# Reciprocal softmax sums: spread over partitions by products on TensorE, or by a store to DRAM and a load back

## The chip, the cores and the metric

The kernel runs on the 8 cores of one Trainium2 chip, every core with the same program and its own slice of the tokens; no core waits for another. The metric is the device time in microseconds of the slowest core. In the views PE is TensorE (PEld its weight loads), DVE is VectorE, ACT is ScalarE, POOL is GpSimd and SP is SyncE, which only issues transfers here.

## The reference, cut to what matters

One encoder layer over two sequences of 1024 tokens, width 1024: a pooling mixer and an attention side by side, an output projection, a gated feed-forward layer and a gated embedding. The change lies in the attention alone:

```python
s = jnp.einsum('bqkgd,bskd->bkgqs', qblk, k, preferred_element_type=jnp.float32) * scale
p = jax.nn.softmax(s, axis=-1).astype(v.dtype)
return jnp.einsum('bkgqs,bskd->bqkgd', p, v)
```

There are 8 query heads of 64 features on 2 key heads. Each core holds 256 query tokens (two tiles of 128). The kernel weighs the values with exponentials that are not yet divided, and multiplies the finished outputs by the reciprocal of each row's sum.

## The kernel before, in words

Every large product is made in three products of rounded parts (`TERMS`: high by high, low by high, high by low). The weights come in 1024-column chunks through a ring of five buffers (`raw`): SP loads a chunk when the low part of the chunk five places earlier has been split (`chunk`, L297 to L303), ACT rounds it into `whi` (`round_chunk`, L783), and DVE or POOL takes the rest into `wlo` (L1038, L1354). Four chunks of the output projection (`out` 1 to 4 in this stage) are rounded and split by POOL alone.

The attention runs in 16 steps of one head and one query tile (`NSTEP`), four steps to a group (`GROUP`; four groups, numbered n, `NGRP`). In step s PE turns the exponentials of step s in two halves (`turn_p`, L508), makes the scores of step s+2 (`scores`, L486), and two eighths of the weighted values of the group before (`weigh`, L518), so that a group's output is complete a group later. ACT makes the exponentials and their sums (`exp`, L889) and copies the turned halves out; DVE takes the row maxima and the low parts (L1203). The order of every engine's work is written out by hand, with semaphores in between.

What happens to the sums of group n:

- DVE takes `rinv`, the reciprocals of 128 tokens by 4 heads, with tokens on partitions, at the end of step 4n+3 (L1216). It waits first until the reciprocals of the group before have been read.
- The outputs have features on partitions and tokens in the free direction, so each reciprocal is wanted in 64 partitions. POOL copies `rinv` out over 64 columns for each head (`scales`, L1416, into `rspread`), and PE turns this with two float products against the identity into PSUM (`spread`, L550); these products stand in PE's order in steps 9 and 13, and behind the first and the second chunk of the output projection.
- ACT moves half of the output across partitions (`cross`, L897), DVE adds it (`attended`, L1179, which signals `o_added`) and multiplies `oturn` by the spread reciprocals in PSUM (`attended_scaled`, L1187, which signals `o_scaled`).
- POOL rounds and splits the scaled output into `mix` (`attended`, L1424, which signals `o_lo`); the output projection reads it on PE (L614 to L640). Chunk 4 there waits for `o_lo` of group 2, and the second token tile of chunk 6 for that of group 3, the last.

SP's order around it, written by hand: chunk `out` 5, a row of gains (`gain_mix`), chunks `out` 6, `out` 7, `proj` 0 and `gate` 0, then a wait for the last weighted values and the core's own tokens (`x1`), then chunks `up` 0 and on (L344 to L358). POOL's order is at L1431 to L1457, PE's at L561 to L640.

Of the kernel before, what the change touches and what calls it, by code (L numbers as in the profile page):

```python
# [19 lines left out]
F32 = mybir.dt.float32  # L20
# [93 lines left out]
def encoder_layer(nc, xt, weights, xown_d, ptok_d, poolw_d, rope_d, gains_d, mask_d, counts_d, ident_d,  # L114
                  cols_d, rows_d, y):
    top = ExitStack()
    with top:
# [3 lines left out]
        def sb(stack, name, shape, dt=F32):  # L121
# [25 lines left out]
        rinv = sb(top, "rinv", [P, GROUP])  # L147
        rspread = sb(top, "rspread", [P, 2 * GROUP, HD])
        spare = sb(top, "spare", [P, 4])
# [83 lines left out]
            "set_up", "one_row", "warm", "u_out", "m_lo", "pw_hi", "pw_lo", "pool_done", "mixp_out", "mixp_lo",  # L233
            "score_done", "max_done", "exp_done", "p_turned", "p_hi", "p_lo", "pv_done", "rinv_ready", "rinv_done", "spread_done",
            "o_crossed", "o_added", "o_scaled", "o_lo", "pt_lo", "mix_done", "m_sq", "gain_in", "rows_in", "x_turned",
# [53 lines left out]
        def _(sp):  # L289
# [75 lines left out]
        def _(pe):  # L365
# [152 lines left out]
            def weigh(n, tiles):  # L518

                g = n % NKV  # L520
                pe.wait_ge(S["p_lo"], 2 * GROUP * (n + 1))
                if n == 0 and tiles[0] == 0:
                    pe.wait_ge(S["v_lo"], 1)
                    pe.wait_ge(S["q_stored"], 4)
                elif tiles[0] == 0:
                    pe.wait_ge(S["mixp_out"], n + 1)
                    if n >= 2:
                        pe.wait_ge(S["o_scaled"], n - 1)
                for kt in tiles:
                    for e in range(2):  # L530
                        last = mm(ps[:, out_bank(n), :], values[:, kt, g].rearrange("p a d -> p (a d)"),
                                  pt[:, (n + 1) % 2, e, kt, :], kt == 0 and e == 0, kt == KT - 1 and e == 1)
                if tiles[-1] == KT - 1:
                    last.then_inc(S["pv_done"], 1)

            def pooled(g):
                pe.wait_ge(S["m_lo"], g + 1)
                pe.wait_ge(S["pw_lo"], 1)

                if g:  # L540
                    pe.wait_ge(S["mixp_out"], g)
                else:
                    pe.wait_ge(S["u_out"], 4)
                if g >= 2:
                    pe.wait_ge(S["o_scaled"], g - 1)
# [4 lines left out]
            def spread(n):  # L550
# [15 lines left out]
            for s in range(NSTEP):  # L566
# [13 lines left out]
                if s >= GROUP:  # L580
                    weigh(s // GROUP - 1, (2 * (s % GROUP), 2 * (s % GROUP) + 1))
                if s % GROUP == 1 and s > 2 * GROUP:
                    spread(s // GROUP - 2)

# [10 lines left out]
            def turn_tokens(n, i, half):  # L595

                pe.wait_ge(S["x1_ready"], 4 * n + 2 * i + half + 1)
                if i:

                    if n:  # L600
                        pe.wait_ge(S["xg_lo"], 2 * KT + half + 1)
                elif n:
                    pe.wait_ge(S["gu_done"], NJ)
                    pe.wait_ge(S["rffn_ready"], 1)
                else:
                    pe.wait_ge(S["o_scaled"], NGRP)
                for j in range(4):
# [6 lines left out]
            for k in range(KT):  # L614
# [14 lines left out]
                if k == 0:  # L629
                    spread(NGRP - 2)  # L630
                    weigh(NGRP - 1, range(KT))
                elif k == 1:
                    spread(NGRP - 1)
            for k in LATE[0:2]:
# [395 lines left out]
        def _(dve):  # L1030
# [155 lines left out]

            def attended_scaled(n):  # L1187
                dve.wait_ge(S["spread_done"], n + 1)
                dve.wait_ge(S["o_added"], n + 1)
# [7 lines left out]
            for s in range(NSTEP):  # L1197
                if s == 3:
                    channels(3)
                for half in range(2):  # L1200
# [4 lines left out]
                    if half == 0 and s + 2 < NSTEP:  # L1205
                        row_max(s + 2)
                    if half == 0 and s % GROUP == 2 and s > 2 * GROUP:
                        attended_scaled(s // GROUP - 2)
                if s % GROUP == 0 and s > GROUP:
                    attended(s // GROUP - 2)  # L1210
                g = s // GROUP
                if s % GROUP == 3:

                    if g:
                        dve.wait_ge(S["rinv_done"], g)
                    V.reciprocal(rinv[:], rowsum[:, GROUP * g:GROUP * (g + 1)]).then_inc(S["rinv_ready"], 1)  # L1216
            for n in (NGRP - 2, NGRP - 1):
                attended(n)
                attended_scaled(n)

# [118 lines left out]
        def _(pool):  # L1339
# [75 lines left out]

            def scales(g):  # L1416

                pool.wait_ge(S["rinv_ready"], g + 1)
                if g >= 2:
                    pool.wait_ge(S["spread_done"], g - 1)  # L1420
# [15 lines left out]
            mixed(0)  # L1436
            scales(0)
            pool.wait_ge(S["late_in"], 16)
# [3 lines left out]
            mixed(1)  # L1442
            scales(1)
            rest_of_chunk(AT[("out", 2)])
# [3 lines left out]
            mixed(2)  # L1448
            scales(2)
            attended(1)  # L1450
            rest_of_chunk(AT[("out", 4)])
            scales(3)
            mixed(3)
# [63 lines left out]
def build(shapes):  # L1517
    nc = bass.Bass("TRN2", target_bir_lowering=False, dynamic_dma_scratch_size=4096)
    args = {k: nc.dram_tensor("in_" + k, s, F32, kind="ExternalInput").ap() for k, s in shapes.items()}
    y = nc.dram_tensor("y", (NQT, P, D), F32, kind="ExternalOutput").ap()  # L1520
    encoder_layer(nc, **args, y=y)
    return nc
# [38 lines left out]
```

## Time and profile before

| what | value |
|---|---|
| time before, median of 2 runs | 390.75 us (374.79 to 406.72) |
| profiled execution, its own time | 358.27 us |
| span of the profiled execution, slowest core | 356.7 us |
| spans of the 8 cores | 354.0 to 356.7 us |
| granted TensorE clock, by core | 0.994 to 1.000 of full speed |
| PE, DVE, ACT, POOL busy | 97%, 63%, 57%, 55% of the span |

The profile is one execution on the slowest core, and times of rows count from the start of its span. A row of the timeline gives start, length, engine, line and operation, with "x" and a count where like instructions were merged, and in brackets the idle time of the engine ahead of it and what ended that. The attention runs from about 72 to 109.5 us, the output projection from 109.5 to 137 us, the feed-forward layer after it.

### The profile page before, as it was taken

Reading aid. Unit: us, or ns where it says so; the run is one execution under the profiler, and the core shown is the slowest. Engines: PE = TensorE matmul, PEld = TensorE weight load, DVE = VectorE, ACT = ScalarE, POOL = GpSimd, SP = SyncE. Lnnn points to the kernel's source line nnn. Section 1 sums busy time; section 2 is a strip of 40 time slices with the busy share of each in tenths; the row PEclk is TensorE's granted clock in tenths of the full one; section 3 lists DMA queues with packets and bytes.
Section 4 is the critical chain, followed back from the end, with each engine's and each line's share of the span. In section 5 each row is a group of like instructions: output and inputs, shape, how many; then the busy total and the mean of one; then the engine's idle time right before and its main releaser. Section 6 shows DMA issues by size and latency. Waiting matters only on the chain.

```text
span 356.7 us, 7095 instructions; the slowest of 8 cores (354.0 to 356.7 us)
## 1 busy us (share of the span) xinstructions
PE 346.9 (97%) x2307; PEld 313.4 (88%) x2307; DVE 226.0 (63%) x289; ACT 203.2 (57%) x317; POOL 195.8 (55%) x173
## 2 busy tenths in 40 slices
PE   7799999999999999999999999999999999999995
PEld 7799899988777887999999999999999999987785
DVE  1598878898983548858664555545545444647834
ACT  3787458788782467875455444544445445467621
POOL 0036875988889300199798665566666666050000
PEclk9989999999999999999999999999999999999999
DMA  5999625622303583437568656676665666663103
GB/s 150 284 293 302 197 63 133 222 88 62 118 2 117 179 234 121 117 122 231 185 210 261 237 178 184 192 214 182 191 207 189 181 192 207 184 186 121 59 2 118
DMA packets 18071, 59.86 MB, mean 168 GB/s; under 512 B 2162, under 2 KB 3314, under 8 KB 17908
## 3 DMA queue, kind: packets, MB, share of 16 engines
q1 hardware_dynamic: 17460, 58.88, 53.3%
q10 hardware_dynamic: 576, 0.53, 0.8%
q8 instruction: 20, 0.33, 0.4%
q14 instruction: 15, 0.12, 0.2%
HBM read 57.31 MB, written 1.05 MB: 164 GB/s over the span
## 4 chain that ended last, share of the span: by engine, by line
PE 93%; DMA 4%; ACT 1%; issue 1%; DVE 0%; SPq 0%; ACTq 0%; DVEq 0%
PE ps L370 87%; PE ps L376 6%; DMA xr<-in_xt 4%; ACT prob L894 1%; ACT h L777 0%; DVE pt L1203 0%; ACT pt L777 0%; DVE gained L1329 0%; DVE yout L1331 0%; SPq L306 0%; ACT gained L1027 0%; ACT qt L777 0%; DVEq L1330 0%; DVEq L1328 0%; DVEq L1201 0%
## 5 line engine op out<-in xcount | busy, mean ns | idle before, releaser
L1354 POOL TENSOR_TENSOR wlo<-raw,whi 128x512 fp32r<-128x512 f32 x108 | 149.8, 1412 | 91.3 <-ACT whi L777 90.6
L777 ACT ACTIVATE whi<-raw 128x1024 fp32r<-128x1024 f32 (+2 forms) x91 | 93.2, 1037 | 57.3 <-PE ps L370 53.9
L370 PE MATMUL ps<-xg,whi 128*128 128x256 f32 x704 | 88.8, 278 | 0.0
L370 PEld LDWEIGHTS ps<-xg,whi 128*128 128x128 f32 x704 | 85.6, 188 | 2.2 <-issue 0.2
L1038 DVE TENSOR_TENSOR wlo<-raw,whi 128x1024 fp32r<-128x1024 f32 x38 | 52.0, 1375 | 46.4 <-ACT whi L777 46.3
L370 PE MATMUL ps<-whi,ff_hl 128*128 128x512 f32 x176 | 58.2, 392 | 0.0
L370 PE MATMUL ps<-xg,wlo 128*128 128x256 f32 x352 | 47.2, 276 | 0.0
L370 PEld LDWEIGHTS ps<-xg,wlo 128*128 128x128 f32 x352 | 43.3, 188 | 0.0
L1303 DVE TENSOR_TENSOR ff<-sil,gu 128x256 f32<-128x256 f32 x22 | 27.6, 1253 | 17.5 <-ACT sil L997 17.5
L370 PEld LDWEIGHTS ps<-whi,ff_hl 128*128 128x128 f32 x176 | 33.1, 188 | 6.1
L370 PE MATMUL ps<-wlo,ff_hl 128*128 128x512 f32 x88 | 34.5, 392 | 0.0
L370 PE MATMUL ps<-whi,h 128*128 128x256 f32 (+1 forms) x160 | 29.2, 315 | 2.5 <-ACT h L777 2.5
L777 ACT ACTIVATE ff_hl<-ff 128x256 fp32r<-128x256 f32 x22 | 9.2, 419 | 33.2 <-DVE ff L1303 33.2
L370 PEld LDWEIGHTS ps<-whi,h 128*128 128x128 f32 x160 | 23.2, 199 | 4.2 <-issue 3.0
L1203 DVE TENSOR_TENSOR pt<-ps,pt 128x512 fp32r<-128x512 f32 x32 | 22.0, 687 | 6.1 <-ACT pt L777 5.9
L1306 DVE TENSOR_TENSOR ff_hl<-ff,ff_hl 128x256 fp32r<-128x256 f32 x22 | 16.1, 731 | 14.8 <-ACT ff_hl L777 14.8
L777 ACT ACTIVATE pt<-ps 128x512 fp32r<-128x512 f32 x32 | 19.2, 599 | 8.2 <-PE ps L376 8.0
L376 PE MATMUL ps<-ident,prob 128*128 128x128 f32 x128 | 19.4, 274 | 1.7 <-DVE pt L1203 1.2
L370 PE MATMUL ps<-whi,mix 128*128 128x512 f32 x64 | 21.0, 397 | 0.0
L370 PE MATMUL ps<-whi,xg 128*128 128x512 f32 (+1 forms) x80 | 21.0, 347 | 0.0
L376 PEld LDWEIGHTS ps<-ident,prob 128*128 128x128 f32 x128 | 15.0, 140 | 6.5 <-issue 4.3
L1176 DVE TENSOR_REDUCE negmax<-ps 128x1 f32<-128x1024 f32 x16 | 19.4, 1215 | 0.5 <-PE ps L370 0.5
(153 smaller groups left out, 507.0 us busy)
## 6 DMA issues: line engine op xcount, KB each, us to landing
raw<-in_weights SPq DMA_DIRECT2D x93, 512.0 KB, 4.3
xr<-in_xt SPq DMA_DIRECT2D x6, 512.0 KB, 8.4
keys<-keys SPq DMA_DIRECT2D x4, 256.0 KB, 4.1
x<-in_xown_d SPq DMA_DIRECT2D x1, 1024.0 KB, 5.6
xr<-in_xt SPq DMA_DIRECT2D x3, 256.0 KB, 7.2
y<-yout SPq DMA_DIRECT2D x3, 256.0 KB, 2.0
counts<-in_counts_d SPq DMA_DIRECT2D x1, 512.0 KB, 4.9
gain_mix<-in_rows_d SPq DMA_DIRECT2D x1, 512.0 KB, 3.4
```

What stands on the lines that cost most here:

```text
L370: return nc.tensor.matmul(out, lhs, rhs, start=start, stop=stop, skip_group_check=True)
L376: return nc.tensor.transpose(out, src, ident[:])
L777: copy = lambda out, src, **k: nc.scalar.activation(out, src, ACT.Copy, **k)
L894: nc.scalar.activation(prob[:, s % 2, :], pair(2 * (s % 2)), ACT.Exp, bias=negmax[:, s:s + 1], accum_out=rowsum[:, s:s + 1]).then_inc(S["e ...
L1038: V.tensor_tensor(wlo[:, c % RING], raw[:, c % RING], f(whi[:, c % RING]), ALU.subtract)\
L1176: V.tensor_reduce(negmax[:, s:s + 1], pair(2 * (s % 2)), AX.X, ALU.max, negate=True)\
L1203: V.tensor_tensor(pt[:, at[0], 1, at[1], at[2]], ps[:, 4 + half, :].rearrange("p (k n) -> p k n", k=4), f(pt[:, at[0], 0, at[1], at[2]]), ...
L1303: V.tensor_tensor(ff[:, j % 2], sil[:, j % 2], gu[:, j % 2, TOK:], ALU.mult).then_inc(S["ff_done"], 1)
L1306: V.tensor_tensor(ff_hl[:, j % (LAG + 1), 1], ff[:, j % 2], f(ff_hl[:, j % (LAG + 1), 0]), ALU.subtract)\
L1354: last = G.tensor_tensor(wlo[:, c % RING, at], raw[:, c % RING, at], f(whi[:, c % RING, at]), ALU.subtract)
```

## The change

The reciprocals go from SBUF to a scratch in DRAM, laid out head by token, and come back over 64 partitions for each head; GpSimd multiplies the outputs by them. The products with the identity, the copies ahead of them and the multiplication on VectorE are gone. TensorE's waits for the scaled outputs (where an output bank is taken again) become waits for the added ones. The cores compute the same thing.

```diff
-        rspread = sb(top, "rspread", [P, 2 * GROUP, HD])
+        rspread = sb(top, "rspread", [P, 2, 2, P])
...
-            for c in range(AT[("out", 6)], AT[("gate", 0)] + 1):
-                chunk(c)
+            def reciprocals(n):
+                sp.wait_ge(S["rinv_ready"], n + 1)
+                sp.dma_start(recips[n].rearrange("h t -> t h"), rinv[:], allow_slow_non_contiguous=True).then_inc(S["rinv_out"], 16)
+                sp.wait_ge(S["rinv_out"], 16 * (n + 1))
+                if n >= 2:
+                    sp.wait_ge(S["o_scaled"], n - 1)
+                for e in range(2):
+                    sp.dma_start(rspread[e * HD:(e + 1) * HD, n % 2],
+                                 recips[n].rearrange("(two e) t -> e two t", e=2)[e].unsqueeze(0).to_broadcast([HD, 2, P]))\
+                        .then_inc(S["rinv_in"], 16)
+
+            reciprocals(0)
+            chunk(AT[("out", 6)])
+            reciprocals(1)
+            chunk(AT[("out", 7)])
+            reciprocals(2)
+            chunk(AT[("proj", 0)])
+            reciprocals(3)
+            chunk(AT[("gate", 0)])
...
     weigh (PE, n >= 2), pooled (PE, g >= 2), turn_tokens (PE):
-                        pe.wait_ge(S["o_scaled"], n - 1)
+                        pe.wait_ge(S["o_added"], n - 1)
...
     spread (PE): the function and its four calls are removed
-                pe.wait_ge(S["rinv_done"], n + 1)
-                pe.wait_ge(S["o_added"], n + 1)
-                for two in range(2):
-                    at = n * GROUP + 2 * two
-                    last = mm(ps[:, out_bank(n), 256 + two * P:256 + (two + 1) * P],
-                              rspread[:, at % (2 * GROUP):at % (2 * GROUP) + 2].rearrange("p h d -> p (h d)"), ident[:], True, True)
-                last.then_inc(S["spread_done"], 1)
...
     attended_scaled (DVE): the function and its four calls are removed
-                V.tensor_tensor(oturn[:], oturn[:], ps[:, out_bank(n), 256:512].rearrange("p (t n) -> p t n", t=2), ALU.mult)\
-                    .then_inc(S["o_scaled"], 1)
...
     the reciprocal (DVE):
-                        dve.wait_ge(S["rinv_done"], g)
+                        dve.wait_ge(S["rinv_out"], 16 * g)
                     V.reciprocal(rinv[:], rowsum[:, GROUP * g:GROUP * (g + 1)]).then_inc(S["rinv_ready"], 1)
...
     scales (POOL): the function and its four calls are removed
-                G.tensor_copy(rspread[:, g % 2 * GROUP:(g % 2 + 1) * GROUP],
-                              rinv[:].unsqueeze(2).to_broadcast([P, GROUP, HD])).then_inc(S["rinv_done"], 1)
...
     attended (POOL):
+                pool.wait_ge(S["o_added"], n + 1)
+                pool.wait_ge(S["rinv_in"], 32 * (n + 1))
+                G.tensor_tensor(oturn[:], oturn[:], rspread[:, n % 2], ALU.mult).then_inc(S["o_scaled"], 1)
                 pool.wait_ge(S["o_scaled"], n + 1)
                 split(mix[:, 0, at[0], at[1]], mix[:, 1, at[0], at[1]], oturn[:]).then_inc(S["o_lo"], 1)
...
+    recips = nc.dram_tensor("recips", (NGRP, GROUP, P), F32, kind="Internal").ap()
```

## Rows read from the trace of the kernel before

**Rows 1.** The page: busy time of each engine; the transfer engines in 40 slices.

```profile
PE 346.9 (97%) x2307; PEld 313.4 (88%) x2307; DVE 226.0 (63%) x289; ACT 203.2 (57%) x317; POOL 195.8 (55%) x173
...
DMA  5999625622303583437568656676665666663103
```

**Rows 2.** The chain of waits by time: start, length, what.

```profile
90.54 1.37 PE ps L370 x8
...
101.21 0.94 PE ps L370 x4
...
104.99 0.91 ACT prob L894
...
108.25 26.65 PE ps L370 x121
```

**Rows 3.** All instructions on the tile rspread.

```profile
L370 PE MATMUL ps<-ident,rspread x16: 270/274/275, 91.3 to 119.5; 128*128 128x128 f32 x16
L1421 POOL COPY rspread<-rinv x4: 396/398/400, 78.1 to 113.1; 128x256 f32<-128x256 f32 x4
```

**Rows 4.** PE in order of time, where the output projection runs.

```profile
112.28 0.61 PE L370 MATMUL ps<-ident,rspread 128*128 128x128 f32 x4
112.64 3.92 PE L370 MATMUL ps<-pt,values 128*128 128x512 f32 x16
...
133.12 0.62 PE L370 MATMUL ps<-whi,mix 128*128 128x512 f32 x2
```

**Rows 5.** ACT in order of time: two late copies of the attention, rounding of gate 0.

```profile
92.44 0.60 ACT L777 ACTIVATE pt<-ps 128x512 fp32r<-128x512 f32 x1 [0.98 <-PE ps L376]
...
104.50 0.60 ACT L777 ACTIVATE pt<-ps 128x512 fp32r<-128x512 f32 x1 [0.70 <-PE ps L376]
...
128.12 1.06 ACT L777 ACTIVATE whi<-raw 128x1024 fp32r<-128x1024 f32 x1 [1.69 <-PE ps L370]
```

**Rows 6.** DVE in order of time.

```profile
98.25 0.17 DVE L1216 RECIPROCAL rinv<-rowsum 128x4 f32<-128x4 f32 x1
99.33 0.69 DVE L1203 TENSOR_TENSOR pt<-ps,pt 128x512 fp32r<-128x512 f32 x1 [0.91 <-ACT pt L777]
...
109.65 0.17 DVE L1216 RECIPROCAL rinv<-rowsum 128x4 f32<-128x4 f32 x1
...
118.08 0.43 DVE L1185 TENSOR_TENSOR oturn<-ps,crossed 64x256 f32<-64x256 f32 x1
```

**Rows 7.** All instructions of line 1190.

```profile
L1190 DVE TENSOR_TENSOR oturn<-oturn,ps x4: 410/416/422, 94.9 to 119.9; 128x256 f32<-128x256 f32 x4
```

**Rows 8.** POOL in order of time.

```profile
99.94 0.73 POOL L1401 TENSOR_TENSOR pooled_in<-win,counts 128x256 f32<-128x256 f32 x1 [0.20 <-POOL win L1395]
...
120.50 1.26 POOL L1409 CAST mix<-oturn 128x256 fp32r<-128x256 f32 x1 [4.59 <-DVE oturn L1190]
121.90 1.53 POOL L1410 TENSOR_TENSOR mix<-oturn,mix 128x256 fp32r<-128x256 f32 x1
```

**Rows 9.** SP in order of time: chunks out 6, out 7 and gate 0, then x1.

```profile
89.70 0.33 SPq L303 DMA_DIRECT2D raw<-in_weights  x1
...
94.94 0.33 SPq L303 DMA_DIRECT2D raw<-in_weights  x1
...
113.20 0.33 SPq L303 DMA_DIRECT2D raw<-in_weights  x1
...
116.67 0.33 SPq L350 DMA_DIRECT2D x<-in_xown_d  x1
```

**Rows 10.** The page on transfers: a queue, and issues with KB each and us to landing.

```profile
q10 hardware_dynamic: 576, 0.53, 0.8%
...
raw<-in_weights SPq DMA_DIRECT2D x93, 512.0 KB, 4.3
...
y<-yout SPq DMA_DIRECT2D x3, 256.0 KB, 2.0
...
ptok<-in_ptok_d SPq DMA_DIRECT2D x1, 256.0 KB, 3.0
```

More of the change, by code:

```diff
@@ L114, in encoder_layer @@
 def encoder_layer(nc, xt, weights, xown_d, ptok_d, poolw_d, rope_d, gains_d, mask_d, counts_d, ident_d,
-                  cols_d, rows_d, y):
+                  cols_d, rows_d, recips, y):
     top = ExitStack()
@@ L233, in encoder_layer @@
             "set_up", "one_row", "warm", "u_out", "m_lo", "pw_hi", "pw_lo", "pool_done", "mixp_out", "mixp_lo",
-            "score_done", "max_done", "exp_done", "p_turned", "p_hi", "p_lo", "pv_done", "rinv_ready", "rinv_done", "spread_done",
+            "score_done", "max_done", "exp_done", "p_turned", "p_hi", "p_lo", "pv_done", "rinv_ready", "rinv_out", "rinv_in",
             "o_crossed", "o_added", "o_scaled", "o_lo", "pt_lo", "mix_done", "m_sq", "gain_in", "rows_in", "x_turned",
@@ L544, in pooled @@
                 if g >= 2:
-                    pe.wait_ge(S["o_scaled"], g - 1)
+                    pe.wait_ge(S["o_added"], g - 1)
                 for m, (a, b) in enumerate(TERMS):
@@ L548, in pooled @@
                 last.then_inc(S["pool_done"], 1)
-            def spread(n):
-                pe.wait_ge(S["rinv_done"], n + 1)
-                pe.wait_ge(S["o_added"], n + 1)
-                for two in range(2):
-                    at = n * GROUP + 2 * two
-                    last = mm(ps[:, out_bank(n), 256 + two * P:256 + (two + 1) * P],
-                              rspread[:, at % (2 * GROUP):at % (2 * GROUP) + 2].rearrange("p h d -> p (h d)"), ident[:], True, True)
-                last.then_inc(S["spread_done"], 1)
             for order in ((0,), (1,)):
@@ L581, in _ @@
                     weigh(s // GROUP - 1, (2 * (s % GROUP), 2 * (s % GROUP) + 1))
-                if s % GROUP == 1 and s > 2 * GROUP:
-                    spread(s // GROUP - 2)
             def tokens(c, i, src, first, final, halves=(0, 1), done=None):
@@ L605, in turn_tokens @@
                 else:
-                    pe.wait_ge(S["o_scaled"], NGRP)
+                    pe.wait_ge(S["o_added"], NGRP)
                 for j in range(4):
@@ L629, in _ @@
                 if k == 0:
-                    spread(NGRP - 2)
                     weigh(NGRP - 1, range(KT))
-                elif k == 1:
-                    spread(NGRP - 1)
             for k in LATE[0:2]:
@@ L1185, in attended @@
                 V.tensor_tensor(oturn[HD:P], o[HD:P, :, 1, :], crossed[HD:P], ALU.add).then_inc(S["o_added"], 1)
-            def attended_scaled(n):
-                dve.wait_ge(S["spread_done"], n + 1)
-                dve.wait_ge(S["o_added"], n + 1)
-                V.tensor_tensor(oturn[:], oturn[:], ps[:, out_bank(n), 256:512].rearrange("p (t n) -> p t n", t=2), ALU.mult)\
-                    .then_inc(S["o_scaled"], 1)
             row_max(0)
@@ L1206, in _ @@
                         row_max(s + 2)
-                    if half == 0 and s % GROUP == 2 and s > 2 * GROUP:
-                        attended_scaled(s // GROUP - 2)
                 if s % GROUP == 0 and s > GROUP:
@@ L1218, in _ @@
                 attended(n)
-                attended_scaled(n)
             def take(n, i, half):
@@ L1436, in _ @@
             mixed(0)
-            scales(0)
             pool.wait_ge(S["late_in"], 16)
@@ L1442, in _ @@
             mixed(1)
-            scales(1)
             rest_of_chunk(AT[("out", 2)])
@@ L1448, in _ @@
             mixed(2)
-            scales(2)
             attended(1)
             rest_of_chunk(AT[("out", 4)])
-            scales(3)
             mixed(3)
@@ L1520, in build @@
     y = nc.dram_tensor("y", (NQT, P, D), F32, kind="ExternalOutput").ap()
-    encoder_layer(nc, **args, y=y)
+    recips = nc.dram_tensor("recips", (NGRP, GROUP, P), F32, kind="Internal").ap()
+    encoder_layer(nc, **args, recips=recips, y=y)
     return nc
```

4 lines of the change are left out of this document (removed).

## The prediction, made before the changed kernel ran

> **What bounds the kernel now.** I read the page first: PE is busy 97% of the span, and DVE, ACT and POOL are busy between 55% and 63% [rows 1]. An average over stages says little about one edit, so I went to the chain of waits in order of time. Where the change lies, from 86 to 137 us, the chain runs along PE's own instructions nearly without a break; its longest piece is 26.65 us of PE alone, from 108.25 to 134.9 us, and that holds the last quarter of the attention's weighing and nearly all of the output projection [rows 2]. So in this stretch a PE instruction taken away is time taken away, and work of another engine counts only when PE waits for it. The reader is to see in the same rows that PE's piece in step 9 is longer (1.37 us, 8 products) than an ordinary one (0.94 us, 4 products): the difference is the spread of a group.
>
> **The change part by part.**
>
> *PE: four spreads go.* Each spread is two float products, in the trace four records of about 274 ns that overlap one another, 16 in all [rows 3]. A record's length is not its price, as products are pipelined. In the loop the price is the difference of the two pieces, 1.37 - 0.94 = 0.43 us [rows 2]. In the output projection the next product begins 112.64 - 112.28 = 0.36 us after the spread began [rows 4]. Two spreads of either kind: 2 x 0.43 + 2 x 0.36 = 1.58 us, all on PE. In the loop something else could be late next: ACT, which copies turned halves. Behind the two spreads of the loop it sat idle for 0.98 and 0.70 us waiting for PE [rows 5], so it can follow when PE comes 0.43 us earlier. I take the full 1.6 us. The bounds: 0.7 us if only the two in the projection count, and at most 3.3 us if DVE's saved work (next part) came on top.
>
> *DVE: four products go.* 4 x 0.416 = 1.7 us [rows 7]. DVE sat idle 0.91 us before one copy of step 11, waiting for ACT [rows 6], and PE's chain passes over it; I count nothing for the likeliest case and the whole 1.7 us in the upper bound.
>
> *POOL: four copies of 0.40 us go* [rows 3], *four products of 128x256 come.* The nearest row is POOL's product of the same shape, 0.73 us [rows 8]. Between an instruction and one that waits for its result POOL lies idle 0.2 us [rows 8], so the net is 4 x (0.93 - 0.40) = 2.1 us more work. The cover is large: after the attention's last split POOL waited 4.59 us for the last outputs [rows 8]. What it then delivers, the last `o_lo`, was ready at 121.90 + 1.53 = 123.43 us and is needed by PE for the second tile of chunk 6, which is the second product of the row at 133.12 [rows 4], that is at 133.35 us: 9.9 us of cover. In the new order the last outputs are added at 118.08 + 0.43 = 118.5 us [rows 6], 0.36 us earlier by the spread that went ahead of them; product, copy and split of 0.93 + 1.26 + 0.14 + 1.53 = 3.9 us, at the lengths these two had beside DVE [rows 8], end near 122.0 us. That is earlier than before, since the spread products and DVE's product no longer stand between.
>
> The row bears on a rule of the Trainium skill that speaks against this edit: "GPSIMD Engine Reference", section 4.1 on engine selection, has two-input elementwise work take about twice as long on GpSimd as on VectorE and advises VectorE. The trace has 0.73 us on POOL against 0.416 us on DVE for this shape, a factor of 1.75, so it agrees. With the cover above, neither factor changes the sum.
>
> *The reciprocals go to DRAM and back.* Before, no such transfer exists, so its cost is bounded. A store of 256 KB landed 2.0 us after its issue, a load of 256 KB 3.0 us [rows 10]. The store here is 2 KB, but in 512 pieces of 4 bytes, as tokens lie in partitions here and side by side there. The nearest price of a small packet is queue q10: 0.8% of 16 engines over 356.7 us for 576 packets is 0.079 us for each [rows 10]. The page's row of transfer engines reaches 9 tenths of all 16 while only tiles of 128 partitions were loaded [rows 1], so such a transfer spreads over all of them: 512 / 16 x 0.079 = 2.5 us, and the store 2.0 + 2.5 = 4.5 us. The bounds are 2.0 us (pieces cost nothing) and 2.0 + 40.4 = 42 us (all 512 through one engine). I take 4.5, as the spread over 16 is what the rows show. The two loads are 128 pieces of 512 bytes together; 3.0 us holds.
>
> *What waits for that, and what is queued behind.* SP now stands still from the issue of each store to its landing. (1) DVE's third reciprocal, due at 98.25 us, waits for the second store. SP issues that behind chunk `out` 6 (89.70 us) [rows 9], at 90.1; by its median a chunk lands 4.3 us after its issue [rows 10], so the store begins to move by 94.0 at the latest and with the 2.5 us of its pieces lands near 96.5: 1.7 us to spare, and behind the reciprocal DVE lay idle another 0.91 us [rows 6]. This is the tightest place. Queued behind that instruction on DVE are the low parts of the exponentials, which PE waits for. (2) The last group: its reciprocals are ready at 109.65 + 0.17 = 109.8 us [rows 6]; store until 114.5, loads until 117.9, just ahead of the last outputs at 118.1; the need at 133.35 leaves 12 us more. (3) The chunks: `out` 7 goes out near 97.3 instead of 94.94, `gate` 0 near 115.2 instead of 113.20 [rows 9]. ACT rounds `gate` 0 at 128.12 us [rows 5], so with 4.3 us to land there are 8 us to spare. The tokens `x1` still wait for the last weighted values, at 116.67 us [rows 9]. All of it is hidden: 0.
>
> *The waits that moved from `o_scaled` to `o_added`* come earlier by construction; PE did not wait at either in the long piece [rows 2], so they bring 0.
>
> **The sum.** The profiled execution took 358.27 us, its span 356.7 and 1.6 around it. 358.27 - 1.6 = 356.7 us, 0.4% less. The median of the two runs shown, 390.75 us, lies 32.5 us above the profiled execution, and the two differ by 32 us among themselves; no row of the profile explains that, and the sum makes no difference to it. The forecast is for an execution like the profiled one. One like the median would be at 390.75 - 1.6 = 389.2 us.
>
> **The rivals.**
>
> *The store is slow.* One mechanism: 512 pieces of 4 bytes take much longer than 32 packets on each engine would, SP stands still for it, and DVE's next reciprocal waits. It decides from a store of about 7 us on, where the 2.6 us of case (1) are used up. Say 12 us (the pieces on four engines: 128 x 0.079 = 10.1, plus 2.0). Then the second store lands near 103.5 (90.1, 1.4 for what remains of the chunk ahead, 12) against 99.2: 4.3 us lost. The third is issued at 104.9, lands at 118.3 against 109.65 + 4.3 = 114.0: 4.3 us more. The fourth lands near 132.8, its loads at 136, the last `o_lo` near 140 against 133.35 + 8.6 = 142: in time; `gate` 0 is about 1 us late. In all 9.6 us lost, 1.6 won: 358.27 + 8 = 366.3 us. For it: no row shows a store of such pieces. Against it: the packets of rows 10, and a chunk of the same count of partitions lands in 4.3 us. The Trainium skill bears on it: "DMA: Bandwidth & Descriptors", rules for kernel authors, has a strided last dimension become one descriptor for each element and advises against it; no row here shows it.
>
> *Only part is won.* The loop is held by ACT and DVE together, not by PE; then the two spreads in it bring nothing and the time is 358.27 - 0.7 = 357.6 us. For it: from 104.99 us the chain does pass through ACT's exponentials [rows 2]. Against: the idle times in rows 5.
>
> *More is won.* DVE's 1.7 us count too: 358.27 - 3.3 = 355.0 us. For it: the same passage of the chain. Against: DVE waits for ACT there.
>
> **How the numbers follow.** Forecast 0.60, only part 0.12, more 0.10, slow store 0.14; 0.04 for something not seen. About 2% (7 us) is what a measurement of this kernel can tell from no change. The first three cases are all within it; of the slow store the larger half is beyond, as 12 us already cost 2.2%. Faster by over 2% would need four times what the edit frees: 0.08, mostly for the unexplained spread of the runs. So faster 0.08, same 0.78, slower 0.14. The likeliest case's own range is 354.5 to 358.5 us. The whole range has at its low end the case of more (355.0) and a slowest core as quick as the quickest of this execution (354.0 of span against 356.7): 355.0 - 2.7 = 352.3, taken as 352. Its high end takes in the slow store at 366 and, as nothing says that the next runs will not lie where the two shown lay, the median less 1.6: 389.2, taken as 390.
>
> **What would show it.** Right: no product on `rspread` on PE, the chain along PE from 107 to about 133 us without a break, POOL's four products near 0.73 us, stores landing in 2 to 6 us. Wrong: DVE idle before its third or fourth reciprocal, or PE waiting for a low part there; SP issuing `gate` 0 after 123 us; stores over 7 us; POOL waiting for the loads beyond 130 us.

## The result, and the profile after

| | before | after |
|---|---|---|
| median | 360.39 us (356.62 to 406.72, 10 runs) | 405.72 us (402.88 to 410.31, 11 runs) |
| profiled execution, its span | 358.27, 356.7 us | 404.86, 403.0 us |
| spans of the 8 cores | 354.0 to 356.7 us | 394.1 to 403.0 us |

The changed kernel is slower: the ratio is 1.128, 95% interval 1.122 to 1.133. The forecast was 356.7 us, and the measured time lies beyond its range. In some executions of every kernel here one die or both run at a lower clock and take longer, which is where the two times shown before the prediction and the medians of some 374 us below come from; the ratios leave such executions out.

The page of the kernel after: busy time, granted clock, transfer engines, the shares of the chain of waits, and POOL's new products.

```profile
PE 354.8 (88%) x2291; PEld 318.5 (79%) x2291; DVE 224.6 (56%) x285; ACT 202.7 (50%) x317; POOL 196.5 (49%) x173
PE   7799999961928949079999999999999999999996
PEclk9999999995888988689999999999999999999999
DMA  6898445311203040694466766746565564663302
PE 65%; DMA 24%; POOL 4%; issue 2%; SPq 2%; ACT 2%; DVE 1%; POOLq 0%; DVEq 0%; ACTq 0%
L1415 POOL TENSOR_TENSOR oturn<-oturn,rspread 128x256 f32<-128x256 f32 x4 | 2.9, 725 | 54.7 <-DMA rspread<-recips 54.7
```

PE lost 16 instructions, the spreads, and has gaps between slices 9 and 18 of 40; before, it was busy 97% of the span [rows 1]. In several of these slices the transfer engines are idle too, and still transfers carry 24% of the chain. That is the sign of a latency, not of a bandwidth. POOL's products take 0.725 us each, as priced from [rows 8].

The chain by time says which transfers they are (start, length, what).

```profile
79.10 18.27 DMA recips<-rinv
...
100.80 17.86 DMA recips<-rinv
...
120.66 22.43 DMA recips<-rinv
...
145.16 18.29 DMA recips<-rinv
...
164.90 6.04 DMA raw<-in_weights
...
183.65 186.09 PE ps L389 x1320
```

Four stores of 2 KB each take 18 to 22 us, one behind the other, from 79.10 to 163.58 us. Behind them comes chunk `gate` 0, which ACT must round before the feed-forward layer. The 1320 products of that layer begin at 183.65 us. In the same view of the kernel before (first an early run of 238 products, whose end serves as a mark below, then the layer):

```profile
16.29 35.20 PE ps L370 x238
...
141.59 181.84 PE ps L370 x1320
```

The 42.1 us between the two starts are the loss, and this core's products took 4.2 us more (186.09 against 181.84; the other cores of this execution show 181.8 to 182.2, and why this one does not is open).

SP in order of time:

```profile
97.43 1.29 SPq L356 DMA_DIRECT2D rspread<-recips  x2
98.83 1.45 SPq L303 DMA_DIRECT2D raw<-in_weights  x1
...
120.04 0.53 SPq L303 DMA_DIRECT2D raw<-in_weights  x1
120.66 0.38 SPq L351 DMA_DIRECT2D recips<-rinv  x1
143.21 1.23 SPq L356 DMA_DIRECT2D rspread<-recips  x2
...
164.90 0.52 SPq L303 DMA_DIRECT2D raw<-in_weights  x1
165.52 0.38 SPq L369 DMA_DIRECT2D x<-in_xown_d  x1
```

Chunk `out` 6 goes out at 98.83 instead of 89.70, `out` 7 at 120.04 instead of 94.94, `gate` 0 at 164.90 instead of 113.20 [rows 9]. SP is a list read in order; whatever stands behind its wait for a store is late by the store.

What the other engines wait for (engine, line, what; total us, times, longest):

```profile
POOL oturn L1415 <- DMA rspread<-recips: 54.7, 4, 19.2
...
DVE rinv L1211 <- DMA recips<-rinv: 33.5, 3, 12.7
...
ACT whi L780 <- DMA raw<-in_weights: 27.0, 5, 20.6
```

DVE's 33.5 us are the waits of the second, third and fourth reciprocals for the store before, since `rinv` has one buffer. In order of time DVE shows what stands behind such a wait:

```profile
97.46 0.18 DVE L1211 RECIPROCAL rinv<-rowsum 128x4 f32<-128x4 f32 x1 [12.31 <-DMA recips<-rinv]
97.94 0.69 DVE L1200 TENSOR_TENSOR pt<-ps,pt 128x512 fp32r<-128x512 f32 x1 [0.30 <-issue]
...
118.75 0.18 DVE L1211 RECIPROCAL rinv<-rowsum 128x4 f32<-128x4 f32 x1 [8.42 <-DMA recips<-rinv]
```

The low parts (L1200) come right after, and PE waits for them: of the 12.31 us of DVE, 11.81 show up as idle time of PE:

```profile
98.77 1.09 PE L395 MATMUL ps<-ident,prob 128*128 128x128 f32 x4 [11.81 <-DVE pt L1200]
99.51 2.05 PE L389 MATMUL ps<-keys,qt 128*128 128x512 f32 x4
```

The second row is the four products of the scores, which take 1.17 us in this view of the kernel before. Windows around that wait show why (from:to, length, busy time of PE, PEld, DVE, ACT, POOL, granted clock, share of transfer engines, GB/s):

```profile
79.00:83.00 4.00, 4.00 (x26) 3.40 (x25) 3.03 (x5) 3.47 (x7) 3.17 (x6) 1.00 0.52 134
83.00:97.00 14.00, 3.96 (x23) 2.96 (x21) 2.15 (x3) 4.14 (x9) 8.93 (x10) 0.75 0.00 1
97.40:104.00 6.60, 5.23 (x19) 4.38 (x20) 5.87 (x9) 2.29 (x4) 0.49 (x1) 0.53 0.65 101
```

After the idle stretch the granted clock is 0.53 on average, that is near the lower of TensorE's two levels, 1.2 of 2.4 GHz. The same rows show the store from inside: issued at 79.10 us, its packets are past the transfer engines by 83 us, and then those engines lie at 0.00 until it is reported at 97.4. So the time is not in passing 512 packets, of which the prediction had made its price; it is in what comes after them, ahead of the report.

### The profile page after: what moved, and what is told of

The parts are those of the page before. It is cut to its first block, busy times and chain, and to the rows that moved or that the text cites. A ratio compares the mean times of both kernels' runs of the same rounds, so it can differ in the third digit from the quotient of the medians.

```text
span 403.0 us, 7067 instructions; the slowest of 8 cores (394.1 to 403.0 us)
## 1 busy us (share of the span) xinstructions
PE 354.8 (88%) x2291; PEld 318.5 (79%) x2291; DVE 224.6 (56%) x285; ACT 202.7 (50%) x317; POOL 196.5 (49%) x173
## 2 busy tenths in 40 slices
DMA packets 21335, 60.39 MB, mean 150 GB/s; under 512 B 4402, under 2 KB 6578, under 8 KB 21172
## 4 chain that ended last, share of the span: by engine, by line
PE 65%; DMA 24%; POOL 4%; issue 2%; SPq 2%; ACT 2%; DVE 1%; POOLq 0%; DVEq 0%; ACTq 0%
PE ps L389 63%; DMA recips<-rinv 19%; DMA xr<-in_xt 3%; PE ps L395 2%; DMA raw<-in_weights 1%; SPq L356 1%; POOL wlo L1348 1%; SPq L303 1%; POOL pooled_in L1396 0%; POOL pooled_in L1395 0%; POOL ptok_hl L1404 0%; ACT L975 0%; ACT L884 0%; POOL win L1384 0%; ACT h L780 0%
## 5 line engine op out<-in xcount | busy, mean ns | idle before, releaser
L389 PE MATMUL ps<-xg,whi 128*128 128x256 f32 x704 | 91.2, 282 | 0.0
L389 PEld LDWEIGHTS ps<-xg,whi 128*128 128x128 f32 x704 | 87.7, 189 | 2.1 <-issue 0.2
L1041 DVE TENSOR_TENSOR wlo<-raw,whi 128x1024 fp32r<-128x1024 f32 x38 | 50.6, 1342 | 61.0 <-ACT whi L780 60.9
L389 PE MATMUL ps<-xg,wlo 128*128 128x256 f32 x352 | 48.7, 281 | 0.0
L389 PEld LDWEIGHTS ps<-xg,wlo 128*128 128x128 f32 x352 | 44.7, 189 | 0.0
L395 PE MATMUL ps<-ident,prob 128*128 128x128 f32 x128 | 21.1, 292 | 20.5 <-DVE pt L1200 19.6
L389 PE MATMUL ps<-whi,mix 128*128 128x512 f32 x64 | 23.7, 439 | 16.5 <-POOL mix L1404 16.5
L395 PEld LDWEIGHTS ps<-ident,prob 128*128 128x128 f32 x128 | 16.5, 151 | 25.9 <-issue 23.2
L1415 POOL TENSOR_TENSOR oturn<-oturn,rspread 128x256 f32<-128x256 f32 x4 | 2.9, 725 | 54.7 <-DMA rspread<-recips 54.7
L389 PEld LDWEIGHTS ps<-whi,mix 128*128 128x128 f32 x64 | 13.5, 211 | 20.2 <-issue 17.3
L1200 DVE TENSOR_TENSOR pt<-ps,pt 128x512 fp32r<-128x512 f32 x32 | 22.0, 688 | 8.0 <-ACT pt L780 7.7
```

Source lines behind the costliest of these rows:

```text
L389: return nc.tensor.matmul(out, lhs, rhs, start=start, stop=stop, skip_group_check=True)
L395: return nc.tensor.transpose(out, src, ident[:])
L1041: V.tensor_tensor(wlo[:, c % RING], raw[:, c % RING], f(whi[:, c % RING]), ALU.subtract)\
L1200: V.tensor_tensor(pt[:, at[0], 1, at[1], at[2]], ps[:, 4 + half, :].rearrange("p (k n) -> p k n", k=4), f(pt[:, at[0], 0, at[1], at[2]]), ...
L1415: G.tensor_tensor(oturn[:], oturn[:], rspread[:, n % 2], ALU.mult).then_inc(S["o_scaled"], 1)
```

## The experiments

All but three start from the kernel after. In those that load an input instead of the scratch, the outputs are scaled by numbers of that input. Times stand beside those of the kernel before on the same chip: 374.75 us for the first four, 356.82 us for the next four, 374.62 us for the next four, 358.75 us for the last four. "Landing" is the time from the issue of a store to that of the loads behind it, or the trace's own number.

**Without the store.** Is the store the whole loss? (SP waits for the loads of the group before instead.)

```diff
-sp.dma_start(recips[n].rearrange("h t -> t h"), rinv[:], ...).then_inc(S["rinv_out"], 16)
-sp.wait_ge(S["rinv_out"], 16 * (n + 1))
-dve.wait_ge(S["rinv_out"], 16 * g)
-recips[n].rearrange("(two e) t -> e two t", e=2)[e]
+rows_d[0, 0:GROUP, 0:P].rearrange("(two e) t -> e two t", e=2)[e]
```

> Leaves out the store to DRAM and the waits for it; the loads bring four rows of an input of the same shape, so the outputs are scaled by other numbers. Theory A (the store's landing is the whole loss, and the prediction's other terms hold: PE 1.6 us won, POOL's products and the loads hidden): 1.6 us under the kernel before, ratio 0.993 to 0.998. Rival B (the products on POOL, the loads or the moved waits cost something of their own): ratio 1.00 or more, with PE waiting for the low part of the last outputs or POOL for the loads behind 130 us.

373.23 us (356.16 to 376.89) against 374.75 (363.68 to 377.33): the two overlap too widely to tell 1.6 us. So the stretches decide. The profiled execution took 356.16 us, its span 354.3. The chain by time:

```profile
16.69 33.67 PE ps L389 x238
...
106.47 25.63 PE ps L389 x113
...
138.88 182.14 PE ps L389 x1320
```

From the end of the first row (50.36 us) to the feed-forward layer it is 88.52 us. The same stretch of the kernel before goes from 51.49 to 141.59, 90.10 us. So 1.58 us are won here and 1.50 on core 0 (88.54 against 90.04), the size of the prediction's term for PE, and PE's long piece is again unbroken (before it was 26.65 us with 121 products [rows 2]). So the whole loss comes from the store and the waits for it.

**Half the pieces.** Is it the number of pieces?

```diff
-sp.dma_start(recips[n]..., rinv[:], ...)
+sp.dma_start(recips[n, 0:2]..., rinv[:, 0:2], ...)
```

> Stores two of the four heads, 256 pieces of 4 bytes in place of 512, and loads these two twice, so half of the heads are scaled by another head's sums. The store lands after 18.3 us with 512 pieces. Theory A1 (each piece costs a fixed time behind the packets): 2.0 + 16.3 / 2 = 10.2 us to land, and the time about 405 - 4 x 8.1 = 373 us. Rival A2 (a fixed latency of such a store, whatever its count): still 18 us and 405 us.

404.72 us. 256 pieces land in 9.3 to 21.8 us, as 512 did (9.9 to 23.0). The number does not set it.

**Pieces 512 bytes apart.** Is it where they lie?

```diff
-recips = nc.dram_tensor("recips", (NGRP, GROUP, P), F32, ...)
+recips = nc.dram_tensor("recips", (NGRP, GROUP, P, 128), F32, ...)
-sp.dma_start(recips[n].rearrange("h t -> t h"), rinv[:], ...)
+sp.dma_start(recips[n, :, :, 0].rearrange("h t -> t h"), rinv[:], ...)
```

> Stores the same 512 pieces of 4 bytes, but 512 bytes apart in a wider scratch; the loads bring rows of an input, so the outputs are scaled by other numbers. Theory A1a (the pieces wait for one another because 16 or more lie in the same small stretch of memory): lands in 4 to 6 us, and the time is within 1% of the kernel before. Rival A1b (each piece costs its time wherever it lies): still 18 us to land and about 405 us.

Two runs took 373.36 and 376.39 us. The same 512 pieces of 4 bytes land in 1.8 to 4.1 us; cores 1 and 4, with a granted clock of 0.998 and 1.000, have spans of 352.6 and 352.7 us. So neither number nor size alone costs much; that the pieces lie side by side in DRAM does, as nothing else of the store was changed.

**The kernel before with the four stores,** for which nobody waits until the end. `rinv` got four buffers for this.

```diff
+sp.wait_ge(S["rinv_ready"], n + 1)
+sp.dma_start(recips[n].rearrange("h t -> t h"), rinv[:, GROUP * n:GROUP * (n + 1)], ...)
```

> The kernel before, with the four stores of 512 pieces added at the places where the change has them; nothing waits for them until the very end and nothing reads them. Theory C (a store of pieces keeps nothing but its own completion: the 14 us with idle transfer engines are latency): within 0.5% of the kernel before, the chunk issued behind a store lands in its usual 4 to 6 us. Rival D (the pieces block the engines' queues): the chunks behind the stores land 14 us late or more, and gate 0 and x1 come late; 5 to 15 us slower than before.

390.51 us (388.40 to 416.67). On cores 0 to 3 of the profiled execution, with a granted clock of 0.985 to 0.994, the spans are 366.0 to 372.5 us, against 354.1 to 354.6 of the same cores before. The theory that only the waits cost is false: the store also holds up what is queued behind it. On core 0, three chunks issued behind the stores took 12.9 to 19.8 us to land (3.9 to 4.0 in the same stretch of that core before) and the tokens `x1` 22.7 (6.2 before). The window 109.5 to 135 us of that core, first here and then in the kernel before (columns as above), has transfer engines busier while they move less:

```profile
109.50:135.00 25.50, 21.84 (x96) 17.34 (x95) 9.01 (x13) 9.22 (x14) 5.17 (x7) 1.00 0.93 96
109.50:135.00 25.50, 25.34 (x120) 20.71 (x119) 11.85 (x16) 11.87 (x21) 6.72 (x9) 1.00 0.57 165
```

Part of this kernel's time is another effect, found below: its feed-forward products took 187.4 us, as `rinv` is wider.

**Reciprocals turned on DVE first,** so that tokens lie side by side before the store (`rinv` and `rturn` are 128x32 here, and SP also waits for the loads of the group before):

```diff
+V.transpose(rturn[:], rinv[:])
-sp.dma_start(recips[n].rearrange("h t -> t h"), rinv[:], ...)
+for b in range(0, P, 32):
+    sp.dma_start(recips[n, :, b:b + 32], rturn[b:b + GROUP, :])
```

> The changed kernel with one thing more: DVE turns the reciprocals in blocks of 32 before the store, so that it writes 16 pieces of 128 bytes (four transfers of four partitions) in place of 512 of 4 bytes; the values are the reference's. Theory A1a (many small pieces in one stretch of memory wait for one another; the rest of the change is as predicted): the four stores land 4 to 5 us after the first is issued, DVE has 4 x 0.3 us more, PE 1.6 us less; ratio 0.993 to 1.000. Rival E (any store under 512 bytes a piece is slow, or any round trip through DRAM comes too late here): stores of 10 us and more, ratio above 1.03.

363.07 us (361.58 to 363.87) against 356.82, ratio 1.0148 (1.0107 to 1.0188). The 16 pieces of 128 bytes land 2.3 to 4.3 us after the first issue, and the feed-forward layer begins at 140.55 us on the slowest core. But its 1320 products take 186.65 to 187.66 us on all 8 cores, not 181.84. The store is cured, and something else costs 5.5 us.

**Four buffers of `rinv`,** so that DVE never waits for a store:

```diff
-dve.wait_ge(S["rinv_out"], 16 * g)
-rinv = sb(top, "rinv", [P, GROUP])
+rinv = sb(top, "rinv", [P, NSTEP])
-V.reciprocal(rinv[:], ...)
+V.reciprocal(rinv[:, GROUP * g:GROUP * (g + 1)], ...)
```

> The changed kernel with four buffers for the reciprocals, so that DVE no longer waits for a store before it makes the next ones. Theory F (SP's own order sets the end: four stores of 18 us one behind the other, with the loads and chunks between, from 79 to 165 us; DVE's waits lie inside that): within 1% of the changed kernel, near 400 us, DVE's three waits of 33.5 us in all gone and PE waiting longer for the last low parts and for gate 0. Rival G (the waits on DVE are the loss, as the slow-store case of the prediction had it): 33 us less, near 372 us.

399.5 us (one run; the kernel after has 405.72). DVE's waits are gone, and SP's four stores still follow one another. 6 us are won, and some 11 would be if the feed-forward products, 187.43 us here, had stayed at 182. So the chain on SP, not DVE's waits, carries most of the loss.

**Pieces 64 bytes apart,** the edit of the pieces 512 bytes apart with (NGRP, GROUP, P, 16).

> As the store with pieces 512 bytes apart, but 64 bytes apart, 512 pieces of 4 bytes over 32 KB; the loads bring rows of an input. With 512 bytes the store landed in 2 to 4 us, with none in 10 to 23. Theory H (it is pieces within one 64-byte stretch that wait for one another): 2 to 5 us, as with 512. Rival I (the stretch is larger): 8 us or more.

360.24 us, landings of 1.8 to 4.2 us. 64 bytes are as good as 512: first stores take 3.2 to 4.1 us over the cores, with 512 bytes 3.3 to 4.1.

**Pieces of 16 bytes without gaps:** `recips` is (NGRP, P, GROUP), tokens by heads, four of them in 64 bytes.

```diff
-sp.dma_start(recips[n].rearrange("h t -> t h"), rinv[:], ...)
+sp.dma_start(recips[n], rinv[:])
```

> The reciprocals of one token side by side: 128 pieces of 16 bytes, without a gap, in 2 KB; the loads bring rows of an input. A cost for each piece (16.3 us for 512) gives 2 + 4.1 = 6 us to land. If what counts is how many pieces lie in one 64-byte stretch (four in place of sixteen) it is also 6 us; if the stretch is 512 bytes (32 in place of 128) 6 us as well; a fixed latency of any gapless store of small pieces gives 10 to 20 us.

355.68 us, landings of 1.7 to 4.4 us, less than the 6 expected by every account of a price for each piece: first stores, at 3.0 to 4.4 us, cost no more than spaced ones.

**Is the slow feed-forward layer of the turned kernel a state of that chip?** The same kernel, and the kernel before, once more on another chip.

> The version with turned reciprocals once more, on whatever chip comes. Its first run began the feed-forward layer 1.0 us earlier than the kernel before, and then needed 187.66 us for the same 1320 products there that took 181.84 before, with the same instructions. Theory J (that longer stretch is no part of this kernel; it came with that load of the program or that chip): about 182 us for the stretch, ratio 0.993 to 1.000. Rival K (something of this version, the round trip through DRAM or its transfers, makes the later products slower): again 186 to 188 us and a ratio near 1.015.

> The kernel before, unchanged, as if it were a change: what two loads of one program differ by. Theory J: the ratio lies within 0.5% of 1, or off it by as much as 1.5% where one of the two loads has the long stretch. Rival K: the stretch of 1320 products takes 181.8 to 182.2 us on all cores and the ratio is within 0.3% of 1.

362.94 us (361.29 to 379.88) against 374.62 (357.43 to 378.21); the second run of the kernel before gave 375.24, so times decide nothing here. But the layer's products took 186.65 to 187.67 us again on all cores, and in the kernel before 181.85 to 182.15 on the four cores of the die at full clock. It belongs to the kernel.

**`gate` 0 ahead of the last store:**

```diff
-reciprocals(3)
 chunk(AT[("gate", 0)])
+reciprocals(3)
```

> The changed kernel with chunk gate 0 loaded ahead of the last store in place of behind it. In the changed kernel the last low part of the outputs was ready at 171.7 us, gate 0 landed at 170.9 and was rounded ahead of the roots, and the first turn of the next stage began at 177.1. Theory F (SP's chain of four stores sets the end; gate 0 adds only what ACT has still to do behind it): 3 to 5 us less, near 401 us, with the chain now ending in the loads of the last reciprocals. Rival (the late low parts alone set the end): within 1 us of the changed kernel.

400.97 us against 405.72. The layer begins at 176.5 to 181.4 us over the cores instead of 178.8 to 184.3: most of the way is still the four stores, now with the last outputs behind the fourth.

**Half the tokens:** 64 partitions, 256 pieces, packed as closely.

```diff
-sp.dma_start(recips[n].rearrange("h t -> t h"), rinv[:], ...)
+sp.dma_start(recips[n, :, 0:HD].rearrange("h t -> t h"), rinv[0:HD, :], ...)
```

> Stores half of the tokens, 256 pieces of 4 bytes as in the run with two heads, but as four stretches of 256 bytes in place of two of 512; the loads bring rows of an input. With two heads the store still took 9 to 22 us, so the count of pieces is not what sets it. Theory L (a fixed time for every gapless store of 4-byte pieces, set by the sixteen pieces that share 64 bytes): 10 to 20 us again. Rival M (the pieces of one row of 512 bytes go one after the other, rows beside each other): about half, 6 to 10 us.

394.78 us, landings of 9.0 to 17.7 us. First stores take 9.6, 9.1 and 8.95 us on cores 1, 3 and 6, and about 15.5 on the others. The pieces fill only 256 of every 512 bytes here, and that does not halve the landing.

**The turned kernel with later tiles moved back:** an unused 16-byte tile behind `rturn`, so that all tiles allocated later lie 256 bytes further than in the kernel before, instead of 240.

```diff
+sb(top, "fill", [P, 4])
```

> The version with turned reciprocals, and an unused tile of 16 bytes a partition behind its two, so that all tiles behind them lie 256 bytes further than in the kernel before, where that version has them 240 (or 224) bytes further. Theory N (where the tiles lie in SBUF sets the price of each product: in every run whose tiles were moved by a size that is no multiple of 64 bytes the 1320 products of the feed-forward layer took 187 us): the stretch takes 182 us again, ratio 0.993 to 0.998. Rival K (the round trip through DRAM makes the later products slower): 187 us and 1.015 as before.

358.95 us against 358.75, ratio 0.9982 (0.9945 to 1.0019). The layer's products are back at 181.84 to 182.14 us on seven cores (186.10 on the slowest). The stretch from the end of the 238 products to the layer lasts 88.47 to 88.55 us on the four cores whose chain shows both ends, against 90.03 to 90.10 on three cores before. So PE's 1.6 us are won here too, but the time, which goes by the slowest core, does not show them. SP in order of time, last group and `gate` 0:

```profile
107.10 1.35 SPq L354 DMA_DIRECT2D recips<-rturn  x4
109.48 1.22 SPq L361 DMA_DIRECT2D rspread<-recips  x2
110.92 0.41 SPq L305 DMA_DIRECT2D raw<-in_weights  x1
```

The store lands 2.4 us after its first issue. POOL in order of time, where the last outputs are scaled, rounded and split:

```profile
115.34 1.65 POOL L1422 TENSOR_TENSOR oturn<-oturn,rspread 128x256 f32<-128x256 f32 x1 [1.17 <-DVE oturn L1194]
117.13 1.26 POOL L1410 CAST mix<-oturn 128x256 fp32r<-128x256 f32 x1
118.54 0.74 POOL L1411 TENSOR_TENSOR mix<-oturn,mix 128x256 fp32r<-128x256 f32 x1
```

POOL waits for DVE's outputs there, not for the loads.

**The kernel before with nothing but moved tiles:** `rinv` 64 bytes wide instead of 16, its first 16 used.

```diff
-rinv = sb(top, "rinv", [P, GROUP])
+rinv = sb(top, "rinv", [P, NSTEP])
```

> The kernel before with nothing changed but the width of the tile of reciprocals, 64 bytes a partition in place of 16, of which it uses the first 16; the tiles behind it move by 48 (or 32) bytes. Theory N: the stretch of 1320 products takes 187 us on every core and the ratio is 1.013 to 1.018. Rival K: 182 us and 1.000.

Two of the four runs took 363.79 and 364.25 us and two 379.58 and 381.04, against 358.75. The products of the layer take 187.42 to 187.45 us on all 8 cores. Groups of PE between 142 and 322 us in this kernel (count, busy us, mean ns):

```profile
L370 PE MATMUL ps<-xg,whi 128*128 128x256 f32 x703 | 91.4, 282 | 0.0
L370 PE MATMUL ps<-whi,ff_hl 128*128 128x512 f32 x155 | 51.7, 395 | 0.0
```

and in the kernel before:

```profile
L370 PE MATMUL ps<-xg,whi 128*128 128x256 f32 x703 | 88.5, 278 | 0.0
L370 PE MATMUL ps<-whi,ff_hl 128*128 128x512 f32 x171 | 56.0, 391 | 0.0
```

(Some records are missing from either trace, hence the unlike counts.) Each product takes 4 ns longer; 1320 of them make 5.3 us of the 5.6. The granted clock is full in both.

**Pieces 8 bytes apart,** eight to 64 bytes: (NGRP, GROUP, P, 2).

> 512 pieces of 4 bytes, 8 bytes apart, so that 8 share 64 bytes (16 in the change, 4 pieces of 16 bytes in the run with tokens side by side, 1 in the runs with 64 or 512 bytes between); the loads bring rows of an input. Theory O (the pieces that share 64 bytes go one after the other, about 0.45 us each, and the two cores that share a memory take turns): 2 + 8 x 0.45 = 5.6 us for the first core of a pair, up to 10 for the other. Rival L (any sharing costs the full 9 to 18 us): 9 us or more for all. Rival P (sharing is cheap until whole 64 bytes are filled): 4 us.

370.5 us. The first store lands in 4.6 to 5.9 us on cores 0, 2, 4 and 7, and in 9.1 to 10.0 on their neighbours, near the 5.6 and 10 expected; the later stores take 7.3 to 12.4 us on all cores.

**Sixteen pieces in 64 bytes, in another order:** tokens by heads, stored as four transfers of one head each.

```diff
+for h in range(GROUP):
+    sp.dma_start(recips[n, :, h:h + 1], rinv[:, h:h + 1], ...)
```

> 512 pieces of 4 bytes in 2 KB as in the change, 16 to each 64 bytes, but laid out token by head and stored as four transfers of one head each, so that 64 bytes hold 4 neighbouring tokens times 4 heads, while in the change they hold 16 tokens of one head; the loads bring rows of an input. Theory O: 9 us or more to land, as sixteen pieces still share 64 bytes. Rival Q (what counts is from how many partitions, and so through how many transfer engines, the pieces of one 64 bytes come): 5 us or less.

400.94 us, landings of 10.5 to 21.9 us. The layout of the 16-byte pieces above, which landed in 1.7 to 4.4 us, is slow as soon as it is written in 4-byte pieces, so the addresses alone do not set the time either.

Taken together:

| pieces of a store | in 64 bytes | landing, us |
|---|---|---|
| 512 of 4 bytes, 512 apart | 1 or fewer | 1.8 to 4.1 |
| 512 of 4 bytes, 64 apart | 1 | 1.8 to 4.2 |
| 16 of 128 bytes | 1 or fewer | 2.3 to 4.3 |
| 128 of 16 bytes, no gap | 4 | 1.7 to 4.4 |
| 512 of 4 bytes, 8 apart | 8 | 4.6 to 12 |
| 256 of 4 bytes, no gap | 16 | 9.0 to 21.8 |
| 512 of 4 bytes, no gap (the change) | 16 | 9.9 to 23.0 |

The middle column orders the last; neither the count of pieces nor their size alone does. What is shown is the order: 4-byte pieces 64 bytes apart or more are quick, 8 apart slower, without gaps slowest, and gapless pieces of 16 bytes or more quick again. A fixed price for each piece in the same 64 bytes is not shown. Taking 2 us as the price of the rest, the quicker first stores would give (5.2 - 2) / 8 = 0.4 us and (9.6 - 2) / 16 = 0.5 us a piece, but then four pieces of 16 bytes should cost 1.2 to 1.5 us more than spaced ones, and they cost nothing. Nor is the unit of 64 bytes shown. Stretches of 16 to 256 bytes order these rows as well; with 16 bytes, four pieces share one in the change, two where they lie 8 apart, and one in each quick run. Against 512 bytes speaks that 64 pieces share them both with half the tokens and at 8 bytes apart, and the quickest landing was 9.0 us in the one and 4.6 in the other.

## Why the prediction was wrong

- **The step that failed is the size of the store's term:** "512 / 16 x 0.079 = 2.5 us, and the store 2.0 + 2.5 = 4.5 us". It measured 9.9 to 23.0 us, and with that the term for what waits behind it, put at 0, became the loss of 42.1 us. The packets do pass in under 4 us, as the windows show, too short for one engine at that price (40.4 us); what sets the landing is how close the pieces lie in DRAM. That the writes wait for one another there is inferred from this. Queue q10's packets, 0.53 MB in 576 [rows 10] and so 0.9 KB each, say nothing about it. The bounds, 2.0 and 42 us, held the value, but the choice between them went by a row of another kind of packet.
- **The slow store was a rival, at 0.14,** with the right mechanism, SP standing still and DVE's reciprocal waiting, and it too was sized by the packets, at 12 us and 366.3 us. Its first place was wrong as well: with 18 us the second reciprocal already waits, 12.31 us, where the prediction began with the third. Even its own 12 us, from 79.10 us on, would have ended at 91.1, behind the 85.15 us at which DVE was ready for the second. And its four stores hardly overlapped with work: they became a chain on SP, each behind SP's own wait for the one before (399.5 us without DVE's waits), and with `gate` 0 at its end. The four landings make 18.27 + 17.86 + 22.43 + 18.29 = 76.9 us, of which the kernel hides less than half.
- **PE's 1.6 us** were right: 1.50 to 1.58 without the store, and as much in the turned kernel with moved-back tiles.
- **DVE's four products counted 0, POOL's product on the four outputs hidden, waits at `o_added` 0:** right once the store lands in 2 to 4 us. In the turned kernel with moved-back tiles POOL waits for DVE, and its last split ends at 119.28 us; counted from the end of the early run of 238 products (49.05 us there, 51.49 before), that is 0.3 us ahead of the 122.0 predicted. Its last product took 1.65 us rather than 0.93; the cover held.
- **Loads, chunks and `gate` 0 hidden by 8 us of slack:** right with a store of that length, since `gate` 0 goes out at 110.92 us there, 61.9 us behind that mark, and 61.7 behind it before. In the kernel after it goes out 51.7 us late.
- **The sum itself** is not refuted by that kernel: it is within 2% of before, ratio 0.9982, whose interval holds the 0.4% forecast and also no gain at all. The stretch shows the 1.6 us; the time does not, as single cores are up to 4 us longer in some executions.
- **Of the signs told,** POOL's 0.73 us came; "stores over 7 us", "SP issuing `gate` 0 after 123 us", DVE idle ahead of its third and fourth reciprocals, and POOL waiting for the loads beyond 130 us (until 169.60) came as well.

At the store a rule of the Trainium skill stood by the rival: "DMA: Bandwidth & Descriptors", rules for kernel authors, lowers a strided last dimension to one descriptor for each element. The trace agrees: packets under 512 bytes rose from 2162 to 4402, with 2290 in the run without the store, and 4 x 512 = 2048 of these 2240 are the elements. The specifications in the same page of the Trainium skill add that below 512 bytes a transfer engine reads, modifies and writes. By that alone all 4-byte pieces should be alike; the runs show 1.8 to 4.2 us when they lie 64 bytes apart and 9.9 to 23.0 when sixteen share that space, so the measurement puts the price on how close the pieces lie.

What stays open: why the same store takes about 9 to 10 us on some cores and twice that on others. In the kernel after, the first store took 9.88 us on core 0 and 18.33 on core 1, 20.47 on core 2 and 10.24 on core 3, 12.83 on core 4 and 18.85 on core 5, but 16.85 and 16.63 on cores 6 and 7. In the run with `gate` 0 ahead of the last store (9.1 to 10.3 us and 17.8 to 19.5) and in that with pieces 8 bytes apart, exactly one of each such pair is quick, and in no run where SP waits for packed stores are both (10.6 us or less). This fits two neighbours that take turns at one memory, or hinder each other there; it is argued only, as no run stored on one core alone.

Open too is which shift of the tiles matters, as addresses are not in the trace; 48 or 240 bytes cost, 256 do not. And single cores took 186.09 or 186.10 us for the layer's products at full clock without such a shift: core 1 of the kernel after, cores 6 and 7 with pieces 64 bytes apart, and core 1 of the turned kernel with moved-back tiles. Why is not known.

## What to carry to other kernels

Before a tile goes to DRAM with its partitions side by side, ask how closely its separate pieces lie there, and if they are of 4 bytes side by side, turn it on chip, write longer pieces (16 bytes were enough here) or space them out (64 bytes were). Here four DVE transposes of 0.21 us, with the tiles moved back, took away the whole loss. A row that prices a transfer must be of the same layout, or the choice between bounds belongs near the bad end when a queue read in order stands still for it. When an edit changes the size of an SBUF tile, compare stretches it never touched, since moving later tiles alone cost some 1.5%.

## What the runs showed of the hardware

- 2 KB stores in gapless 4-byte pieces can hold up the 512 KB loads behind them, whose landing on one core went from 3.9 to 4.0 up to 12.9 to 19.8 us, with the transfer engines counted busy at 0.93 while they moved 96 GB/s.
- Tiles of the same content at other places in SBUF lengthened float products from 278 to 282 ns and from 391 to 395 ns, at full granted clock.
- After PE's 11.81 us of idle time the granted clock was 0.53 over the 6.6 us from 97.40 us on, near its lower level, so a stall is dearer than its own length: the scores took 2.05 us there against 1.17 us.
